# Cross-attention with queries and keys kept as high and low parts, and three fp32r passes for a score product

### What is the reference?

```python
def memory_cross_attention(u, mem_n, w_q, w_kv, w_o):
    b, s, _ = u.shape
    m = mem_n.shape[1]
    q = (u @ w_q).reshape(b, s, XATTN_HEADS, XATTN_HEAD_DIM)
    k, v = jnp.split(mem_n @ w_kv, 2, axis=-1)
    k = k.reshape(b, m, XATTN_HEADS, XATTN_HEAD_DIM)
    v = v.reshape(b, m, XATTN_HEADS, XATTN_HEAD_DIM)
    scores = jnp.einsum('bshd,bmhd->bhsm', q, k).astype(jnp.float32) * XATTN_SCALE
    probs = jax.nn.softmax(scores, axis=-1).astype(v.dtype)
    o = jnp.einsum('bhsm,bmhd->bshd', probs, v).reshape(b, s, D_MODEL)
    return o @ w_o
```

### Which lines change?

Queries and keys are kept as two fp32r arrays each, a high and a low part. For each of the 16 blocks VectorE scales the block in its bank, ScalarE copies it from there into the high part, VectorE waits for that copy and writes the difference as the low part. A score product becomes three fp32r passes. The parts lie in stretches of `yy` and `xx` that are free then, and the two fp32 arrays are gone from the arena, so that what follows them there moves down.

```diff
-    (mem_sb, kTt, qTt, Vx, Pm, px0, px1, xnm, xsm, xrs) = arena(
-        (8, S), (8, S), (8, S), (2, 1024), (2, 2, S), (2, S), (2, S), (2, 4), (2, 4), (2, 4))
+    (mem_sb, Vx, Pm, px0, px1, xnm, xsm, xrs) = arena(
+        (8, S), (2, 1024), (2, 2, S), (2, S), (2, S), (2, 4), (2, 4), (2, 4))
+    qTt = [tens["yy"][:, at:at + 8 * S].rearrange("p (a s) -> p a s", a=8) for at in (16 * S, 2 * YCOLS - 8 * S)]
+    kTt = [xp[:, at:at + 8 * S].rearrange("p (a s) -> p a s", a=8) for at in (0, XCOLS // 2)]
+    THREE = ((0, 0), (0, 1), (1, 0))
...
+    def turned_part_vector(e, kind, b, dst, row):
+
+        o = main.at(kind, b)[:, 0:S]
+        e.tensor_tensor(o, o, row, ALU.mult).then_inc(*v_step.done(kind, b))
+        e.wait_ge(*s_high.of(kind, b))
+        e.tensor_tensor(dst[1][:, b, :], o, dst[0][:, b, :].bitcast(F), ALU.subtract).then_inc(*v_out.done(kind, b))
+
+    def turned_part_scalar(e, kind, b, dst):
+        e.wait_ge(*v_step.of(kind, b))
+        e.activation(dst[0][:, b, :], main.at(kind, b)[:, 0:S], ACT.Copy).then_inc(*s_high.done(kind, b))
...
             for b in range(2):
-                m = e.matmul(o[:, 0:S], qTt[:, 2 * hd + b, 128 * st:128 * st + 128], kTt[:, 2 * hd + b, :],
-                             start=(b == 0), stop=(b == 1))
+                for i, k in THREE:
+                    m = e.matmul(o[:, 0:S], qTt[i][:, 2 * hd + b, 128 * st:128 * st + 128], kTt[k][:, 2 * hd + b, :],
+                                 start=(b == i == k == 0), stop=(b == i == 1))
...
-            e.tensor_tensor(qTt[:, b, :], main.at("xq", b)[:, 0:S], row_of(NQ), ALU.mult).then_inc(*v_out.done("xq", b))
+            turned_part_vector(e, "xq", b, qTt, row_of(NQ))
...
-            e.tensor_tensor(kTt[:, b, :], main.at("xk", b)[:, 0:S], NM.row, ALU.mult).then_inc(*v_out.done("xk", b))
+            turned_part_vector(e, "xk", b, kTt, NM.row)
...
                 norm_high(e, NM, c)
                 norm_square(e, NM, c)
+            turned_part_scalar(e, "xq", b, qTt)
         norm_root(e, NM)
         split_for(e, "xv", 0)
         norm_row(e, NM)
         for b in range(8):
             split_for(e, "xk", b)
+            turned_part_scalar(e, "xk", b, kTt)
```

### What did one profiled run look like?

The page is one execution under the profiler, slowest core; times in us unless marked ns, Lnnn a source line. Parts: engine busy times, 40 slices in busy tenths (PEclk is TensorE's granted clock), DMA queues, the critical chain, the costliest instruction groups (busy, mean ns, idle before and its releaser), DMA issues.

```text
span 1215.6 us, 22041 instructions
## 1 busy us (share of the span) xinstructions
PE 1204.9 (99%) x8521; PEld 1118.3 (92%) x8521; DVE 623.2 (51%) x1415; ACT 739.7 (61%) x1403; POOL 977.1 (80%) x772
## 2 busy tenths in 40 slices
PE   8999999999999999999999999999999999999998
PEld 8999999999998888889999999998889988888886
DVE  6585654765645444312944677753556235444411
ACT  6556756566757666545646788874357347666642
POOL 4776678775779999899789677789899749999795
PEclk9999999999999999999999999999999999999999
DMA  6543445544445555555466555555556435655552
GB/s 245 174 149 129 143 143 184 170 158 141 140 157 191 192 190 191 177 194 187 163 206 209 177 178 186 182 173 188 167 201 226 164 111 176 208 185 184 186 191 104
DMA packets 60057, 213.38 MB, mean 176 GB/s; under 512 B 6672, under 2 KB 6960, under 8 KB 59824
## 3 DMA queue, kind: packets, MB, share of 16 engines
q1 hardware_dynamic: 57600, 207.74, 50.8%
q10 hardware_dynamic: 2352, 4.23, 1.2%
HBM read 210.86 MB, written 1.08 MB: 174 GB/s over the span
## 4 chain that ended last, share of the span: by engine, by line
PE 97%; DVE 1%; ACT 1%; DMA 0%; issue 0%; SPq 0%; DVEq 0%
PE bank L395 23%; PE bank L366 16%; PE bank L368 15%; PE bank L367 15%; PE bank L398 12%; PE bank L1591 2%; PE bank L1590 2%; PE bank L1592 2%; PE bank L1029 1%; PE bank L940 1%; PE bank L2044 1%; PE bank L2407 1%; PE bank L2409 1%; PE bank L2408 1%; PE bank L2459 1%; PE bank L2437 1%
## 5 line engine op out<-in xcount | busy, mean ns | idle before, releaser
L325 POOL TENSOR_TENSOR wlo<-raw,whi 128x512 fp32r<-128x512 f32 x768 | 976.9, 1303 | 225.7 <-ACT whi L317 224.9
L317 ACT ACTIVATE whi<-raw 128x1024 fp32r<-128x1024 f32 x387 | 404.9, 1053 | 57.6 <-DMA raw<-w_dram 29.8
L366 PE MATMUL bank<-xx,whi 128*128 128x256 f32 (+1 forms) x1216 | 352.4, 290 | 0.0
L368 PE MATMUL bank<-xx,wlo 128*128 128x256 f32 (+1 forms) x1216 | 343.8, 283 | 0.0
L367 PE MATMUL bank<-xx,whi 128*128 128x256 f32 (+1 forms) x1216 | 343.8, 283 | 0.0
L366 PEld LDWEIGHTS bank<-xx,whi 128*128 128x128 f32 x1216 | 229.1, 188 | 2.8 <-issue 1.6
L367 PEld LDWEIGHTS bank<-xx,whi 128*128 128x128 f32 x1216 | 229.5, 189 | 1.2 <-issue 1.0
L368 PEld LDWEIGHTS bank<-xx,wlo 128*128 128x128 f32 x1216 | 229.0, 188 | 0.0
L395 PE MATMUL bank<-xx,whi 128*128 128x512 f32 x768 | 193.2, 393 | 0.0
L395 PEld LDWEIGHTS bank<-xx,whi 128*128 128x128 f32 x768 | 137.9, 188 | 24.4
L366 PE MATMUL bank<-yy,whi 128*128 128x256 f32 (+1 forms) x390 | 113.5, 291 | 0.0
(11 more groups left out here) (316 smaller groups left out, 1606.2 us busy)
## 6 DMA issues: line engine op xcount, KB each, us to landing
raw<-w_dram SPq DMA_DIRECT2D x387, 512.0 KB, 3.3
ar<-sums_dram ACTq DMA_DIRECT2D x16, 256.0 KB, 3.9
h<-x_dram SPq DMA_DIRECT2D x4, 272.0 KB, 5.9
ar<-mem_dram SPq DMA_DIRECT2D x1, 1024.0 KB, 5.7
out_dram<-ar SPq DMA_DIRECT2D x4, 256.0 KB, 2.2
cst<-con_dram SPq DMA_DIRECT2D x1, 789.0 KB, 7.2
ar<-fin_dram SPq DMA_DIRECT2D x1, 512.0 KB, 4.5
cst<-con_dram SPq DMA_DIRECT2D x1, 134.0 KB, 6.9
```

Source lines behind the costliest of these rows:

```text
L317: e.activation(whi[:, i % NSPL, :], raw[:, i % NRAW, :], ACT.Copy).then_inc(*whi_done.done(i))
L325: return e.tensor_tensor(wlo[:, q, c0:c1], raw[:, i % NRAW, c0:c1], whi[:, q, c0:c1].bitcast(F), ALU.subtract)
L366: e.matmul(o, wh, both[:, 0, :], start=(i == 0), stop=False)
L368: m = e.matmul(o, wl, both[:, 0, :], start=False, stop=(i == len(feed) - 1))
```

### How fast was the old version?

| | |
|---|---|
| median of three runs | 1216.49 us |
| the profiled execution | 1217.45 us, its span 1215.6 us |
| PE busy | 1204.9 us (99%) |
| PEld busy | 1118.3 us (92%) |
| POOL busy | 977.1 us (80%) |
| ACT busy | 739.7 us (61%) |
| DVE busy | 623.2 us (51%) |

### Faster or slower?

The kernel now needs 0.62% more time.

The changed kernel takes 1224.59 us (median of six executions, 1223.11 to 1224.89) against 1216.47 us before: the ratio is 1.0062, 95% interval 1.0052 to 1.0072. It is slower, by more than the forecast of 1218.9 us says, and lies outside of the forecast range.

The account below looks back on a forecast made before the run. TensorE was taken to bound the stretch of queries and keys. Saving, memory norm wait and softmax waits summed to -1.3 + 2.7 + 1.0 = +2.4 us, giving 1218.9 us, range 1216.0 to 1221.2 us.

Parts of the forecast that it names:

- That TensorE bounds this part: Queries and keys: TensorE busy practically throughout; other engines' work counts only where TensorE waits for it.
- The saving: Score products: twelve fp32r passes take 1.41 us against 1.73 us, saving 0.32 us a head, 1.3 us in four.
- the new wait at the memory norm: TensorE's sum of squares waits for VectorE's last addition, behind added work for query blocks 3 to 6: 2.7 us.
- 2.7 us: New TensorE wait at the memory norm: 4 x 0.9 = 3.6 us of additions, less about 0.9 us of slack.
- 0.9 us of slack: Memory norm: slack subtracted from 3.6 us of added VectorE work; its idle time per query block was 0.77 us.
- waits count in full: Queries and keys: TensorE's own work and its waits each count at their full length.
- The waits behind the softmaxes: Transposition behind each softmax: 0.8 us of wait at head 0, 0.2 us for the other heads.
- The fear that ScalarE's copies hold back the splitting of weights: ScalarE's copies delay its splitting of weights, which could cost a further 1 to 2 us.
- The strongest way to the other side: VectorE and ScalarE steps overlap better, both waits vanish, only the saving stays: 1215.2 us; faster by over 0.2%: chance 0.04.

### Why was the prediction wrong?

The main cause, stated outright: TensorE asks for the sum of squares of the memory norm right behind the queries, and the new VectorE and ScalarE steps of the query blocks stand ahead of that norm's last addition. TensorE waits 4.4 us there, where it waited 0.2 us, and then runs 3.4 us at half clock, which costs 1.7 us more. With the whole change in place and this sum asked for four row tiles later (and one slot of weights split earlier on ScalarE), the kernel took 1217.0 us against 1217.2 us of the kernel before. With nothing of the change and only a wait of 4.2 us at this place, it took 1222.5 us against 1217.2 us.

- That TensorE bounds this part, and that other engines' work counts only through its waits: right. VectorE and ScalarE got 8.5 and 6.2 us more busy time, and nearly all of it is free once the one wait is gone.
- The saving, 0.32 us in a head by twelve passes in 1.41 us instead of 1.73 us: right to the hundredth in the trace. The passes alone, in the kernel before, gave 1215.8 us against 1217.2 us, with an interval that just reaches no change.
- The place and the cause of the new wait at the memory norm: right. Its size, "2.7 us", is the first step that failed: the wait grew by 4.2 us. The terms that the prediction did count came true: four times a subtraction of 0.34 us and a turn over ScalarE of 0.54 us (0.88 us from the start of a scaling to the start of its subtraction, 928.40 to 929.28 us, less 0.34 us for the scaling itself) make 3.5 us, less 0.9 us of slack. What it lacked were 2.0 us by which the norm's eight low parts grew on VectorE, from 6.8 to 8.8 us; with them the terms make 4.6 us, somewhat more than the trace shows. They have two SBUF inputs and last 0.47 us while GpSimd is idle and up to 1.50 us when it has just started. In the trace of after, ScalarE splits a slot of weights only behind its waits for VectorE and its copies, so that GpSimd gets the last slots one at a time, after gaps of almost 1 us, and twice GpSimd starts again less than 0.1 us before VectorE comes to such a step. With the subtractions moved one block later these eight took 7.2 us, the wait was 0.3 us, and the kernel took 1217.0 us. That the collisions with GpSimd make up the 2.0 us is read from the traces; no run changed them alone.
- The second step that failed was left out altogether: the sum took a wait at its own length. That TensorE's "waits count in full" is too little where the clock answers to them. Here the clock was 0.50 for 3.4 us behind a wait of 4.4 us, and 0.57 over the 4 us behind one of 2.0 us. Had the forecast wait of 2.7 us come true, the wait of 2.0 us put alone into the kernel before, which cost 2.7 to 3.0 us in the median, says that it too would have cost more than its length. The Trainium skill, TensorE: Matmul & The Clock Gate, section "HAM oscillation — how this bites in real kernels", tells of TensorE at half clock behind waits for data; the traces agree, and show it at a wait of 2.0 us as well.
- The waits behind the softmaxes, "0.8 us" at head 0 and 0.2 us for the other heads together, were 1.0 us there and 0.2, 0.2 and 0.7 us at the other three: the right kind, but too small, above all at the last head. At head 0 a part was missed: the load of the exponential's table (1.28 us) ran in ScalarE's idle time at 957.56 us before, and now comes behind the copy of a key block, at 967.17 us. The first maximum is done at 968.12 us, the load only at 968.45 us, and the exponential starts at 968.46 us. Together with the saving the heads come out at +0.1 us, where the prediction had -0.3 us.
- The fear that ScalarE's copies hold back the splitting of weights and starve TensorE: no trace shows such a wait. GpSimd does get its slots late (gaps of almost 1 us), and that delay acts, as far as the traces tell, through its collisions with VectorE.
- The strongest way to the other side, both waits vanishing for 1215.2 us: the variants in which the large wait vanished took 1217.0 us, because the softmax waits stayed.

The sum by the traces is -0.3 (start of the program) + 4.2 (wait) + 1.7 (clock) + 0.1 (heads) = +5.7 us, which is the difference of the spans. The medians differ by 8.1 us, and by 6.8 us in a second set of runs. Of the 8.1 us, 1.0 us is that the traced execution of before was longer than its median (1217.45 against 1216.47 us), and 1.5 us that the traced one of after was shorter than its own (1223.11 against 1224.59 us). So 1 to 2 us of most executions of the changed kernel are in neither of the two traces taken; a lower mean clock goes with them, and their place wasn't found.

### What carries over to other kernels?

A handoff added to engines that are not the bottleneck is priced at the next point where the bottleneck asks them for something: list the steps that stand ahead of it in program order on every engine of the chain, and see whether it already waits there. Here it waited 0.2 us, and VectorE had only about 1 us of idle time left ahead of that point, for 3.5 us of new work. Then either ask later (the sum moved behind other ready work) or hand over later (the second half of the exchange one block on); each of the two took back all of the loss here. And price an idle TensorE above its length: 4.2 us of waiting alone cost 5.3 to 5.8 us, and 2.0 us cost 2.7 to 3.0 us.

### What did the runs show of the hardware?

- A wait of TensorE of 2.0 us was followed by a stretch of 3.4 us at half clock in the traced execution. Seven of ten executions of that kernel, the traced one among them, were about 1 us longer than the other three, which suggests that the stretch does not come each time.
- A VectorE operation with two SBUF inputs took 0.47 us beside an idle GpSimd and 1.50 us when a GpSimd subtraction of 1.3 us had started just before it. Beside a GpSimd that was never idle such operations took 0.52 to 0.54 us and 1.18 to 1.19 us in turn: the same eight took 7.2 us there, and 8.8 us where GpSimd had twice been started just before one of them.
- ScalarE's table load of 1.28 us ran right behind the instruction before the first use of its function: at 957.56 us, 4.7 us ahead of that use, in the kernel before. With a copy that waits for VectorE put in between, it ran at 967.17 us, and the use started when it ended.
